# Block compression of a paged key/value cache: the pages of three sequences loaded by kind (keys, then values) instead of by halves

## The chip, the cores and the metric

The kernel runs on one core of a Trainium2 chip. The metric is the device time of one execution in microseconds (us), here the median of three timed runs. A second source is the profile of one execution, with a record of every instruction on the five engines: TensorE (PE, whose weight loads are listed apart as PEld), VectorE (DVE), ScalarE (ACT), GpSimd (POOL) and SyncE (SP). DMAs are issued from the queues of SP, ACT and POOL.

## The reference

The reference is one inference step of a hybrid decoder layer: a SwiGLU feed-forward half-step, a mixing step with two attention branches, and a second SwiGLU half-step, for one prompt of 1024 tokens and for eight sampled sequences of eight new tokens each, which have 4096 past tokens in a paged cache (32 pages of 128 tokens for each sequence, found through a page table). The change concerns one part of the mixing step, the compression of past keys and values into blocks of 64 tokens:

```python
def nsa_compress(kb, w1, b1, w2):
    hid = jax.nn.gelu(jnp.einsum('bnphd,pde->bnhe', kb, w1) + b1)
    return hid @ w2

def nsa_prepare(kv4, cmp_w1, cmp_b1, cmp_w2):
    B_, L = kv4.shape[:2]
    blocks = kv4.reshape(B_, L // NSA_BLOCK, NSA_BLOCK, 4, NSA_KV_HEADS, HD)
    ck = nsa_compress(blocks[:, :, :, 0], cmp_w1[0], cmp_b1[0], cmp_w2[0])
    cv = nsa_compress(blocks[:, :, :, 1], cmp_w1[1], cmp_b1[1], cmp_w2[1])
    ...
```

A block has 64 tokens (index `p`), two key/value heads (`h`) and 64 dimensions (`d`). The sum over `p` and `d` has 4096 terms with a weight of its own for keys (kind 0) and for values (kind 1). It runs for all pages of the eight sequences and for the prompt's own eight pages.

## The kernel before, in words

The program is a row of stages with a barrier of all engines between them. Around the change these are `gates` (attention gates and queries are read back from HBM, and the first pages are fetched ahead), two small stages (`lambda_scale`, `sign`), and `compress`. After `compress` come the selection and the attention of the sampled sequences, which need its results.

`compress` works in three rounds `g`. A round is a trio of three sequences, 96 pages; in the last round the third member is the prompt with eight pages of its own. A page is 128 tokens (the partitions) by 256 columns: 128 of keys and 128 of values, each two heads by 64 dimensions. A trio is cut in two halves (`c`), each 48 pages with keys and values; the buffer `pages` has a slot for each half. `load_pages` fetches the pages of one half in three shares, one on the queue of SP (share 0), one on ACT's (1), one on POOL's (2): 16 pages each, as a loop of two passes of eight, and every pass first reads eight page numbers from the table into registers (L880) and then issues eight DMAs (L883). A half's slot is filled again as soon as DVE has read all of it (`slot_filled`). The first half of round 0 is loaded in `gates`: behind twelve small DMAs on SP and on ACT, and ahead of the sigmoids on ACT and of one DMA on SP (L1690) for which the second sigmoid waits.

DVE turns a half into 8 slots (4 of keys, 4 of values) of 16 dimensions by 96 columns in `turned`, of which two are in flight (L1029). For each slot PE runs 16 fp32 products (L955), one dimension each: 128x128 weights (`w1`, which holds the weight of a dimension twice on its diagonal, for the two blocks of a page), 96 moving columns (48 pages by two heads). Every fp32 product is two weight loads and two MATMUL records in the trace. 64 products add up in PSUM; ACT then applies the GELU (L1003) and writes `hid`. On ACT the order is: weights, load of (0, second half), then for each half its two GELUs and the load of the same half of the next round; so a load on ACT stands behind GELUs, and GELUs behind a load. When both halves of a round are done, PE runs `project_blocks` (L966, L971) and DVE copies the blocks out.

Of the kernel before, what the change touches and what calls it, by code (L numbers as in the profile page):

```python
# [28 lines left out]
P = 128  # L29
# [427 lines left out]
NSA_H, KVH, GRP, HD, DIFF_H = 8, 2, 4, 64, 4  # L457
# [214 lines left out]
TILES = SEQ // P  # L672
# [193 lines left out]
PAGES = 32  # L866
BLK = 64
NBLK = 64
N_POOL = 320


TRIO = 3
CHUNK = TRIO * PAGES // 2


def load_pages(nc, G, eng, which, g, c, s):

    share, unroll = CHUNK // 3, 8
    with eng.Fori(0, share // unroll) as p:
        _, numbers = nc.values_load_multi_w_load_instructions(  # L880
            G.pt[0:1, bass.ds(g * (TRIO * PAGES) + c * CHUNK + s * share + p * unroll, unroll)], engines=[which], min_val=0, max_val=N_POOL - 1)
        for n, page in enumerate(numbers):
            eng.dma_start(G.pages[:, c, bass.ds(p * unroll + (s * share + n), 1), :, :, :].rearrange("t a k h d -> t (a k h d)"),  # L883
                          G.cache_nsa[bass.ds(page, 1), :, 0:2 * P].rearrange("a t n -> (a t) n")).then_inc(G.page_in[c][s], 16)


def compress(nc, G):
# [2 lines left out]

    trio, chunk, share = TRIO, CHUNK, CHUNK // 3
    rounds = (NB + 1) // trio
    npages = trio * PAGES
    with ExitStack() as ctx:
        def sb(name, shape, dt=F32):
            return ctx.enter_context(nc.sbuf_tensor(f"cp_{name}", shape, dt))
        w1 = G.w1
# [6 lines left out]
        turned = sb("turned", [P, 2, DIMS, chunk, KVH])  # L906
        sem = sem_maker(nc, ctx, "cp")
        cleared, weights_in = sem("cleared"), sem("weights_in")

# [3 lines left out]
        c_ready, c_copied = sem("c_ready"), sem("c_copied")  # L913
        block = ctx.enter_context(nc.Block())

        def load(eng, which, g, c, s):
            eng.wait_ge(cleared, 2)
            if g > 0:
                eng.wait_ge(slot_filled, ((g - 1) * 2 + c + 1) * 2 * parts)
            load_pages(nc, G, eng, which, g, c, s)  # L920

        @block.gpsimd
        def _(pool):
            pool.memset(w2k[:], 0.0).then_inc(cleared, 1)
            pool.memset(w2v[:], 0.0).then_inc(cleared, 1)

            load(pool, mybir.EngineType.Pool, 0, 1, 2)
            for g in range(1, rounds - 1):
                for c in range(2):
                    load(pool, mybir.EngineType.Pool, g, c, 2)  # L930
            load(pool, mybir.EngineType.Pool, rounds - 1, 0, 2)

            pool.wait_ge(slot_filled, (rounds - 1) * 4 * parts)
            pool.dma_start(pages[:, 1, share:share + TILES, :, :, :].rearrange("t a k h d -> t a (k h d)"),
                           G.nsa_p[:, 0:2 * P].rearrange("(a t) n -> t a n", t=P)).then_inc(page_in[1][2], 16)

        @block.sync
        def _(sp):
            load(sp, mybir.EngineType.SP, 0, 1, 0)
            for g in range(1, rounds):  # L940
                for c in range(2):
                    load(sp, mybir.EngineType.SP, g, c, 0)

        @block.tensor
        def _(pe):
            def hidden(g, c):
                for kind in range(2):
                    if g * 2 + c > 0:
                        pe.wait_ge(hid_done[kind], g * 2 + c)
                    for part in range(parts):  # L950
                        n = kind * parts + part
                        pe.wait_ge(slot_filled, (g * 2 + c) * (2 * parts) + n + 1)
                        for i in range(DIMS):
                            d = part * DIMS + i
                            mm = pe.matmul(G.ps[:, kind, 0:chunk * KVH], w1[:, kind, d, :], turned[:, n % 2, i, :, :].rearrange("p a h -> p (a h)"),  # L955
                                           start=(d == 0), stop=(d == HD - 1))
                        mm.then_inc(slot_used, 1)

            def project_blocks(g):
                pe.wait_ge(hid_done[0], g * 2 + 2)  # L960
# [6 lines left out]
                pe.wait_ge(hid_done[1], g * 2 + 2)  # L967
# [12 lines left out]
            hidden(rounds - 1, 0)  # L980
            hidden(rounds - 1, 1)
            project_blocks(rounds - 1)

        @block.scalar
        def _(act):
            act.wait_ge(cleared, 2)
            for kind in range(2):
                for half in range(2):
                    part = slice(half * HD, (half + 1) * HD)
                    for h in range(KVH):  # L990
                        dst = w2k[part, half, h, h * HD:(h + 1) * HD] if kind == 0 else w2v[part, half, :]
# [5 lines left out]
            def gelu(g, c):  # L997
                for kind in range(2):
                    act.wait_ge(weights_in, 16 * 8)
                    act.wait_ge(slot_used, (g * 2 + c) * (2 * parts) + (kind + 1) * parts)  # L1000
                    if g > 0:
                        act.wait_ge(c_ready, g)
                    act.activation(hid[:, kind, c * chunk:(c + 1) * chunk, :], G.ps[:, kind, 0:chunk * KVH].rearrange("p (a h) -> p a h", h=KVH),  # L1003
                                   ACT.Gelu_apprx_tanh, bias=b1[:, kind:kind + 1]).then_inc(hid_done[kind], 1)

            load(act, mybir.EngineType.Activation, 0, 1, 1)
            for g in range(rounds - 2):
                for c in range(2):
                    gelu(g, c)
                    load(act, mybir.EngineType.Activation, g + 1, c, 1)  # L1010
            gelu(rounds - 2, 0)
            load(act, mybir.EngineType.Activation, rounds - 1, 0, 1)
            gelu(rounds - 2, 1)
            for c in range(2):
                gelu(rounds - 1, c)

        @block.vector
        def _(dve):
            def turn_pages(g, c, last=False):

                for s in range(3):
                    dve.wait_ge(page_in[c][s], g * (16 * share) + (16 * share, 0, 16)[s if last else 0])
                for kind in range(2):
                    for part in range(parts):
                        n = kind * parts + part
                        before = (g * 2 + c) * (2 * parts) + n
                        if before >= 2:
                            dve.wait_ge(slot_used, before - 1)
                        dve.tensor_copy(turned[:, n % 2, :, :, :],  # L1029
                                                 pages[:, c, :, kind, :, part * DIMS:(part + 1) * DIMS].rearrange("p a h d -> p d a h")).then_inc(slot_filled, 1)  # L1030

            def keep_blocks(g):
                dve.wait_ge(c_ready, g + 1)
# [4 lines left out]
            for g in range(rounds):  # L1038
                turn_pages(g, 0)
                if g > 0:  # L1040
                    keep_blocks(g - 1)
                turn_pages(g, 1, g == rounds - 1)
            keep_blocks(rounds - 1)


# [1316 lines left out]
def step_kernel(nc, a):  # L2362
# [18 lines left out]
    with ExitStack() as ctx:  # L2381
# [33 lines left out]
        with ExitStack() as mix:  # L2415
# [13 lines left out]
            with ExitStack() as part:  # L2429
# [6 lines left out]
                with ExitStack() as loaded:  # L2436
                    chunk_sem = sem_maker(nc, loaded, "pages")
                    G.page_in = [[chunk_sem(f"page_in{c}_{s}") for s in range(3)] for c in range(2)]
                    G.pages = placer(loaded)("pages", [P, 2, CHUNK, 2, KVH, HD])
# [138 lines left out]
```

## Time and profile before

| what | value |
|---|---|
| time, median of 3 runs | 4077.1 us (4076.53 to 4081.79) |
| span of the profiled execution, first to last instruction | 4069.9 us |
| time of the median outside such a span | 7.2 us |
| `gates` on SP, from its first DMA to the end of its last | 1527.31 to 1551.73 us |
| PE in `compress`, first product to end of the last | 1573.04 to 1751.79 us |
| L955: MATMUL records, busy | 1536, 175.5 us |
| DVE copies of L1029 | 48 of 1.5 us |
| page DMAs (L883) on SP, POOL, ACT | 96, 80, 80 of 128 KB |

The profiler gives its execution no time of its own beside the span; the difference of 7.2 us is what lies around a span. All places in the trace are given in us from the span's start. In a timeline row "x16" is a run of 16 like instructions, and the time beside the start is that from the start of the first to the end of the last; a "q" at an engine's name marks its sequencer, which issues DMAs.

### The profile page before, as it was taken

To read this page: it belongs to the slowest core of one execution; us is meant where nothing else is said; L and a number is where in the kernel's file an instruction comes from. 1 tells how busy PE (TensorE), PEld (TensorE's weight loads), DVE (VectorE), ACT (ScalarE), POOL (GpSimd) and SP (SyncE) were. 2 spreads that over 40 slices of the span, in tenths; PEclk is the share of its full clock that TensorE was granted. 3 is DMA by queue.
4 is the path that set the end of the run, shared out by engine and by line. 5 is a ranking of instruction groups with operands and counts; after the bars stand their busy time and mean duration, and the time that the engine had idled before them with its cause. 6 is when DMAs were issued, how large, how long until landed. Compare 5 with 4: busy or idle time off the path is not lost. (4 is left out here: it accounts for less than half of the span.)

```text
span 4069.9 us, 64330 instructions
## 1 busy us (share of the span) xinstructions
PE 3478.7 (85%) x24226; PEld 3189.5 (78%) x24226; DVE 1608.1 (40%) x3437; ACT 1067.9 (26%) x2012; POOL 386.2 (9%) x506
## 2 busy tenths in 40 slices
PE   3999999974999935969889687999777599999995
PEld 3999999964999925956666465777776499999994
DVE  5332333353010102436665564555533432332325
ACT  3212122122111110024444354444322212221212
POOL 2000000013000003223333100000000200000001
PEclk7999999987999977989999899999888799999997
DMA  2111111102532256559999411000350111111111
GB/s 81 42 46 36 41 51 41 46 0 92 131 91 90 81 207 195 156 208 357 353 355 343 139 31 29 6 6 4 100 189 14 45 39 46 41 52 41 43 34 44
DMA packets 276424, 401.58 MB, mean 99 GB/s; under 512 B 32742, under 2 KB 205159, under 8 KB 276183
## 3 DMA queue, kind: packets, MB, share of 16 engines
q1 hardware_dynamic: 238198, 309.41, 23.5%
q0 software_dynamic: 24368, 79.26, 5.4%
q10 hardware_dynamic: 13680, 10.72, 0.9%
q8 instruction: 90, 1.47, 0.2%
q14 instruction: 88, 0.71, 0.1%
HBM read 356.04 MB, written 47.27 MB: 99 GB/s over the span
## 5 line engine op out<-in xcount | busy, mean ns | idle before, releaser
L423 PE MATMUL ps<-f_hh,f_wh 128*128 128x364 f32 x2112 | 696.0, 330 | 81.7 <-DVE f_wl L368 81.7
L423 PE MATMUL ps<-f_hl,f_wh 128*128 128x364 f32 x2112 | 695.7, 329 | 0.0
L423 PE MATMUL ps<-f_hh,f_wl 128*128 128x364 f32 x2112 | 695.5, 329 | 0.0
L423 PEld LDWEIGHTS ps<-f_hh,f_wh 128*128 128x128 f32 x2112 | 398.0, 188 | 83.0 <-issue 83.0
L423 PEld LDWEIGHTS ps<-f_hl,f_wh 128*128 128x128 f32 x2112 | 398.4, 189 | 0.0
L423 PEld LDWEIGHTS ps<-f_hh,f_wl 128*128 128x128 f32 x2112 | 398.3, 189 | 0.0
L368 DVE TENSOR_TENSOR f_wl<-f_raw,f_wh 128x1024 fp32r<-128x1024 f32 x132 | 157.2, 1220 | 506.0 <-ACT f_wh L342 495.4
L573 PE MATMUL ps<-pj_hh,pj_wh 128*128 128x364 f32 (+1 forms) x936 | 308.6, 330 | 52.3 <-DVE pj_wl L558 52.3
L443 PE MATMUL ps<-f_uh,f_wl 128*128 128x364 f32 x1056 | 348.1, 330 | 0.0
L443 PE MATMUL ps<-f_ul,f_wh 128*128 128x364 f32 x1056 | 346.1, 328 | 0.0
L443 PE MATMUL ps<-f_uh,f_wh 128*128 128x364 f32 x1056 | 345.5, 327 | 0.0
L398 DVE TENSOR_TENSOR f_f<-ps,f_f 128x1092 f32<-128x1092 f32 x176 | 228.1, 1296 | 267.6 <-PE ps L443 267.6
L573 PE MATMUL ps<-pj_hl,pj_wh 128*128 128x364 f32 (+1 forms) x936 | 308.5, 330 | 0.0
L573 PE MATMUL ps<-pj_hh,pj_wl 128*128 128x364 f32 (+1 forms) x936 | 308.4, 330 | 0.0
L342 ACT ACTIVATE f_wh<-f_raw 128x1024 fp32r<-128x1024 f32 x132 | 134.8, 1055 | 409.8 <-PE ps L443 409.2
L573 PEld LDWEIGHTS ps<-pj_hh,pj_wh 128*128 128x128 f32 (+1 forms) x936 | 174.7, 187 | 54.4 <-DVE pj_wl L558 52.9
L558 DVE TENSOR_TENSOR pj_wl<-pj_raw,pj_wh 128x1024 fp32r<-128x1024 f32 x39 | 47.8, 1226 | 423.7 <-ACT pj_wh L536 423.7
L955 PE MATMUL ps<-cp_turned,w 128*128 128x96 f32 x1536 | 175.5, 278 | 42.2 <-DMA cp_b<-cmp_b 42.2
L955 PEld LDWEIGHTS ps<-cp_turned,w 128*128 128x128 f32 x1536 | 175.0, 195 | 42.5 <-DMA cp_b<-cmp_b 42.4
L443 PEld LDWEIGHTS ps<-f_ul,f_wh 128*128 128x128 f32 x1056 | 198.8, 188 | 0.0
L443 PEld LDWEIGHTS ps<-f_uh,f_wl 128*128 128x128 f32 x1056 | 198.7, 188 | 0.0
L443 PEld LDWEIGHTS ps<-f_uh,f_wh 128*128 128x128 f32 x1056 | 198.2, 188 | 0.0
(375 smaller groups left out, 5622.0 us busy)
## 6 DMA issues: line engine op xcount, KB each, us to landing
dpage<-cache_diff_kv SPq DMA_DIRECT2D x256, 512.0 KB, 8.3
f_raw<-ffn_w SPq DMA_DIRECT2D x132, 512.0 KB, 4.3
npage<-cache_nsa_kv POOLq DMA_DIRECT2D x256, 128.0 KB, 6.0
z_scratch<-pj_z POOLq DMA_DIRECT2D x38, 546.0 KB, 3.2
pj_raw<-w_in SPq DMA_DIRECT2D x38, 512.0 KB, 4.2
pages<-cache_nsa_kv SPq DMA_DIRECT2D x96, 128.0 KB, 3.3
pages<-cache_nsa_kv POOLq DMA_DIRECT2D x80, 128.0 KB, 4.9
pages<-cache_nsa_kv ACTq DMA_DIRECT2D x80, 128.0 KB, 5.0
```

The costliest lines, as they stand in the source:

```text
L342: act.activation(wh[:, j % 3, :], raw[:, j % 3, :], ACT.Copy).then_inc(w_high, 1)
L368: dve.tensor_tensor(wl[:, j % 3, :], raw[:, j % 3, :], wh[:, j % 3, :].bitcast(F32), ALU.subtract).then_inc(w_split, 1)
L398: dve.tensor_tensor(acc, G.ps[:, s:s + NCH, 0:CH], acc, ALU.add).then_inc(down_added[o % 2], 1)
L423: last = pe.matmul(G.ps[:, s + c, 0:CH], w[a][:, j % 3, k * P:(k + 1) * P], h[b][:, k, c * CH:(c + 1) * CH], start=(k == 0 and n == 0), st ...
L443: last = pe.matmul(G.ps[:, s + c, 0:CH], w[a][:, (4 + m) % 3, o * P:(o + 1) * P], uu[b][:, m, c * CH:(c + 1) * CH], start=(m == 0 and n == ...
L558: dve.tensor_tensor(wl[:, j, :], raw[:, j, :], wh[:, j, :].bitcast(F32), ALU.subtract).then_inc(w_split[j], 1)
L573: last = pe.matmul(G.ps[0:cols, 3 * j + c, 0:CH], w[a][:, j, k * cols:(k + 1) * cols], h[b][:, k, c * CH:(c + 1) * CH], start=(k == 0 and ...
L955: mm = pe.matmul(G.ps[:, kind, 0:chunk * KVH], w1[:, kind, d, :], turned[:, n % 2, i, :, :].rearrange("p a h -> p (a h)"), start=(d == 0), ...
```

## The change

The pages of a trio are loaded by kind: slot 0 of `pages` takes the keys of all 96 pages, slot 1 the values. A DMA moves half a page (64 KB, rows of 512 bytes in place of 1 KB); a load is 32 of them on each queue in place of 16, four passes of the loop in place of two. The buffers keep their size. A load is released when all slots of its kind in the round before have been read. DVE turns a (round, kind) into 8 slots of 8 dimensions by 192 columns, still 1536 elements a partition. A product has 192 moving columns, and there are 384 products in place of 768; the six steps (round, half) become six steps (round, kind). The projection of round g moves behind the key products of round g + 1. ACT runs one GELU of 192 columns before each load instead of two of 96. The prompt's pages come by two DMAs, one of each kind. The load that stands in `gates` is now the keys of round 0: 32 DMAs on each queue.

```diff
-CHUNK = TRIO * PAGES // 2
-def load_pages(nc, G, eng, which, g, c, s):
-    share, unroll = CHUNK // 3, 8
-    with eng.Fori(0, share // unroll) as p:
+TRIO_PAGES = TRIO * PAGES
+def load_pages(nc, G, eng, which, g, kind, s):
+    unroll = 8
+    with eng.Fori(0, PAGES // unroll) as p:
         _, numbers = nc.values_load_multi_w_load_instructions(
...
-            eng.dma_start(G.pages[:, c, bass.ds(p * unroll + (s * share + n), 1), :, :, :].rearrange("t a k h d -> t (a k h d)"),
-                          G.cache_nsa[bass.ds(page, 1), :, 0:2 * P].rearrange("a t n -> (a t) n")).then_inc(G.page_in[c][s], 16)
+            eng.dma_start(G.pages[:, kind, bass.ds(p * unroll + (s * PAGES + n), 1), :, :].rearrange("t a h d -> t (a h d)"),
+                          G.cache_nsa[bass.ds(page, 1), :, kind * P:(kind + 1) * P].rearrange("a t n -> (a t) n")).then_inc(G.page_in[kind][s], 16)
...
-        DIMS = 16
+        DIMS = 8
...
-                eng.wait_ge(slot_filled, ((g - 1) * 2 + c + 1) * 2 * parts)
-            load_pages(nc, G, eng, which, g, c, s)
+                eng.wait_ge(slot_filled, ((g - 1) * 2 + kind + 1) * parts)
+            load_pages(nc, G, eng, which, g, kind, s)
...
-                            mm = pe.matmul(G.ps[:, kind, 0:chunk * KVH], w1[:, kind, d, :], turned[:, n % 2, i, :, :].rearrange("p a h -> p (a h)"),
+                        mm = pe.matmul(G.ps[:, kind, 0:npages * KVH], w1[:, kind, d, :], turned[:, part % 2, i, :, :].rearrange("p a h -> p (a h)"),
...
-            for g in range(rounds - 1):
+            hidden(0, 0)
+            hidden(0, 1)
+            for g in range(1, rounds):
                 hidden(g, 0)
+                project_blocks(g - 1)
                 hidden(g, 1)
-                project_blocks(g)
-            hidden(rounds - 1, 0)
-            hidden(rounds - 1, 1)
             project_blocks(rounds - 1)
...
+            load(act, mybir.EngineType.Activation, 0, 1, 1)
+            for g in range(rounds):
                 for kind in range(2):
...
+                    if g + 1 < rounds:
+                        load(act, mybir.EngineType.Activation, g + 1, kind, 1)
...
-            for g in range(rounds - 2):
-                for c in range(2):
-                    gelu(g, c)
-                    load(act, mybir.EngineType.Activation, g + 1, c, 1)
```

On PE the products of the six steps stand like this in the program before (first five rows of the stage; `cp_turned` is what DVE turned, `w` the weights, `cp_hid` the GELU's output):

```order
L955 MATMUL ps<-cp_turned,w 128x96 x256
L966 MATMUL ps<-cp_hid,cp_w2k 128x96 x4
L971 MATMUL ps<-cp_w2v,cp_hid 32x64 x12
L955 MATMUL ps<-cp_turned,w 128x96 x256
L966 MATMUL ps<-cp_hid,cp_w2k 128x96 x4
```

and like this in the changed one:

```order
L951 MATMUL ps<-cp_turned,w 128x192 x192
L962 MATMUL ps<-cp_hid,cp_w2k 128x96 x4
L967 MATMUL ps<-cp_w2v,cp_hid 32x64 x12
L951 MATMUL ps<-cp_turned,w 128x192 x128
L962 MATMUL ps<-cp_hid,cp_w2k 128x96 x4
```

The first projection has moved from behind two steps of 128 products to behind three steps of 64, and every product is twice as wide.

On ACT a GELU stands between two loads; before, around the load of (1, second half) (a loop's body is listed once, `ISA` is a register instruction, `TENSOR_LOAD pt` the fetch of page numbers):

```order
L879 COMPARE_AND_BRANCH
L1003 ACTIVATE cp_hid<-ps,cp_b 128x96 x2
L879 UNCONDITIONAL_BRANCH
L879 ISA
L880 TENSOR_LOAD pt
L880 ISA x16
L883 ISA
L883 REGISTER_ALU
L883 DMA pages<-cache_nsa_kv 128x256
```

and in the changed kernel around the load of (1, values):

```order
L879 COMPARE_AND_BRANCH
L1000 ACTIVATE cp_hid<-ps,cp_b 128x192
L879 UNCONDITIONAL_BRANCH
L879 ISA
L880 TENSOR_LOAD pt
L880 ISA x16
L883 ISA x2
L883 DMA pages<-cache_nsa_kv 128x128
```

The order of GELU and load is the same; the body of the loop has the same number of DMAs, each of half the columns, and for values a second `ISA` where a `REGISTER_ALU` stood. The loop runs four times in place of two.

## Rows read from the trace of the kernel before

**Rows 1.** The page's first line: span and instructions.
```profile
span 4069.9 us, 64330 instructions
```
**Rows 2.** Stretches of the stage: busy time of each engine, granted clock, DMA share, GB/s.
```profile
1530.00:1556.00 26.00, 0.81 (x8) 0.69 (x7) 1.28 (x5) 1.84 (x3) 8.75 (x16) 0.50 0.85 255
...
1573.00:1580.00 7.00, 6.96 (x33) 6.96 (x34) 0.00 (x0) 0.00 (x0) 2.96 (x6) 0.51 1.03 338
1580.00:1705.00 125.00, 125.00 (x1152) 124.63 (x1152) 51.86 (x36) 4.02 (x9) 37.49 (x53) 1.00 0.64 201
1705.00:1752.00 47.00, 47.00 (x424) 47.00 (x423) 18.73 (x14) 1.15 (x4) 0.00 (x0) 1.00 0.01 4
```
**Rows 3.** Groups of instructions, 1527 to 1757 us: busy, mean ns, idle before, releaser.
```profile
L1029 DVE COPY cp_turned<-pages 128x1536 f32<-128x1536 f32 x48 | 72.1, 1504 | 110.8 <-PE ps L955 110.0 <-PEq L55 0.8
```
**Rows 4.** PE's timeline in the stage: start, us, instruction.
```profile
1573.04 27.14 PE L955 MATMUL ps<-cp_turned,w 128*128 128x96 f32 x212 [42.23 <-DMA cp_b<-cmp_b]
...
1635.32 57.41 PE L955 MATMUL ps<-cp_turned,w 128*128 128x96 f32 x512
...
1694.38 57.41 PE L955 MATMUL ps<-cp_turned,w 128*128 128x96 f32 x512
```
**Rows 5.** PE's timeline elsewhere: fp32 products of 128 columns, then the next instruction.
```profile
2567.16 1.95 PE L1842 MATMUL ps<-pn_v,pn_sT 128*128 128x128 f32 x16
2568.95 0.60 PE L1817 MATMUL ps<-pn_k,pn_q 128*128 128x256 f32 x2
```
**Rows 6.** PE, fp32 products of 364 columns: timeline; then durations min/median/max in ns.
```profile
904.80 2.00 PE L245 MATMUL ps<-f_f,ones 128*128 128x364 f32 x6
...
L245 PE MATMUL ps<-f_f,ones x48: 469/469/973, 898.7 to 920.7; 128*128 128x364 f32 x48
```
**Rows 7.** SP's timeline in `gates`.
```profile
1530.78 4.23 SPq L1674 DMA_DIRECT2D gates_s<-z_scratch  x12
1538.64 12.31 SPq L883 DMA_DIRECT2D pages<-cache_nsa_kv  x16
1551.18 0.55 SPq L1690 DMA_DIRECT2D gates_s<-gates_s  x1
```
**Rows 8.** ACT's timeline in `compress`.
```profile
1568.23 1.32 ACTq L995 DMA_DIRECT2D cp_b<-cmp_b  x2
1572.38 12.23 ACTq L883 DMA_DIRECT2D pages<-cache_nsa_kv  x16
1590.88 1.28 ACT L1003 ACT_TABLE_LOAD   x1 [30.48 <-PE ps L955]
...
1605.19 0.34 ACT L1003 ACTIVATE cp_hid<-ps,cp_b 128x96 f32<-128x96 f32 x1 [12.67 <-PE ps L955]
1607.99 12.22 ACTq L883 DMA_DIRECT2D pages<-cache_nsa_kv  x16
```
**Rows 9.** POOL's timeline in `compress`; in brackets idle time and what ended it.
```profile
1568.16 0.54 POOL L883 DMA_DIRECT2D pages<-cache_nsa_kv  x1 [3.78 <-issue]
...
1602.87 5.47 POOL L883 DMA_DIRECT2D pages<-cache_nsa_kv  x8 [20.08 <-issue]
1610.80 6.67 POOL L883 DMA_DIRECT2D pages<-cache_nsa_kv  x8 [2.47 <-issue]
```
**Rows 10.** Durations of single DMA issues, ns min/median/max, and of the loop's register instruction.
```profile
L883 SPq FUSED_REGOPS  x96: 74/74/108, 1538.4 to 1703.8; - x96
...
L883 SPq DMA_DIRECT2D pages<-cache_nsa_kv x96: 337/342/1498, 1538.6 to 1704.0; - x96
...
L883 POOL DMA_DIRECT2D pages<-cache_nsa_kv x80: 538/538/1828, 1531.0 to 1675.1; - x80
...
L1674 SPq DMA_DIRECT2D gates_s<-z_scratch x12: 302/306/389, 1530.8 to 1534.7; - x12
```
**Rows 11.** DMA issues, 1440 to 1800 us: KB each, median us to landing.
```profile
pages<-cache_nsa_kv POOLq DMA_DIRECT2D x80, 128.0 KB, 4.9
pages<-cache_nsa_kv ACTq DMA_DIRECT2D x80, 128.0 KB, 5.0
...
gates_s<-z_scratch SPq DMA_DIRECT2D x12, 0.2 KB
```

More of the change, by code:

```diff
@@ L914, in compress, with load @@
         block = ctx.enter_context(nc.Block())
-        def load(eng, which, g, c, s):
+        def load(eng, which, g, kind, s):
             eng.wait_ge(cleared, 2)
             if g > 0:
-                eng.wait_ge(slot_filled, ((g - 1) * 2 + c + 1) * 2 * parts)
-            load_pages(nc, G, eng, which, g, c, s)
+                eng.wait_ge(slot_filled, ((g - 1) * 2 + kind + 1) * parts)
+            load_pages(nc, G, eng, which, g, kind, s)
         @block.gpsimd
@@ L928, in _ @@
             for g in range(1, rounds - 1):
-                for c in range(2):
[L930 to L935, printed above, removed]
+                for kind in range(2):
+                    load(pool, mybir.EngineType.Pool, g, kind, 2)
+            for kind in range(2):
+                pool.wait_ge(slot_filled, ((rounds - 2) * 2 + kind + 1) * parts)
+                pool.dma_start(pages[:, kind, 2 * PAGES:2 * PAGES + TILES, :, :].rearrange("t a h d -> t a (h d)"),
+                               G.nsa_p[:, kind * P:(kind + 1) * P].rearrange("(a t) n -> t a n", t=P)).then_inc(page_in[kind][2], 16)
         @block.sync
@@ L940, in _, with hidden @@
             for g in range(1, rounds):
-                for c in range(2):
-                    load(sp, mybir.EngineType.SP, g, c, 0)
+                for kind in range(2):
+                    load(sp, mybir.EngineType.SP, g, kind, 0)
         @block.tensor
         def _(pe):
[L946 to L954, printed above, removed]
-                            mm = pe.matmul(G.ps[:, kind, 0:chunk * KVH], w1[:, kind, d, :], turned[:, n % 2, i, :, :].rearrange("p a h -> p (a h)"),
-                                           start=(d == 0), stop=(d == HD - 1))
-                        mm.then_inc(slot_used, 1)
+            def hidden(g, kind):
+                if g > 0:
+                    pe.wait_ge(hid_done[kind], g)
+                for part in range(parts):
+                    pe.wait_ge(slot_filled, (g * 2 + kind) * parts + part + 1)
+                    for i in range(DIMS):
+                        d = part * DIMS + i
+                        mm = pe.matmul(G.ps[:, kind, 0:npages * KVH], w1[:, kind, d, :], turned[:, part % 2, i, :, :].rearrange("p a h -> p (a h)"),
+                                       start=(d == 0), stop=(d == HD - 1))
+                    mm.then_inc(slot_used, 1)
             def project_blocks(g):
-                pe.wait_ge(hid_done[0], g * 2 + 2)
+                pe.wait_ge(hid_done[0], g + 1)
                 if g > 0:
@@ L966, in project_blocks @@
                         pe.matmul(keys, w2k[:, half, h, :], hid[:, 0, :, h], start=(h == 0), stop=(h == KVH - 1))
-                pe.wait_ge(hid_done[1], g * 2 + 2)
+                pe.wait_ge(hid_done[1], g + 1)
                 for s in range(trio):
@@ L1002, in gelu @@
                         act.wait_ge(c_ready, g)
-                    act.activation(hid[:, kind, c * chunk:(c + 1) * chunk, :], G.ps[:, kind, 0:chunk * KVH].rearrange("p (a h) -> p a h", h=KVH),
+                    act.activation(hid[:, kind, :, :], G.ps[:, kind, 0:npages * KVH].rearrange("p (a h) -> p a h", h=KVH),
                                    ACT.Gelu_apprx_tanh, bias=b1[:, kind:kind + 1]).then_inc(hid_done[kind], 1)
-            load(act, mybir.EngineType.Activation, 0, 1, 1)
-            for g in range(rounds - 2):
-                for c in range(2):
-                    gelu(g, c)
-                    load(act, mybir.EngineType.Activation, g + 1, c, 1)
@@ L1011, in _, with turn_pages @@
[L1011 to L1015, printed above, removed]
+                    if g + 1 < rounds:
+                        load(act, mybir.EngineType.Activation, g + 1, kind, 1)
         @block.vector
         def _(dve):
-            def turn_pages(g, c, last=False):
+            def turn_pages(g, kind):
                 for s in range(3):
[L1022 to L1030, printed above, removed]
+                    arrived = (g + 1) * 16 * PAGES
+                    if s == 2 and g == rounds - 1:
+                        arrived = g * 16 * PAGES + 16
+                    dve.wait_ge(page_in[kind][s], arrived)
+                for part in range(parts):
+                    before = (g * 2 + kind) * parts + part
+                    if before >= 2:
+                        dve.wait_ge(slot_used, before - 1)
+                    dve.tensor_copy(turned[:, part % 2, :, :, :],
+                                    pages[:, kind, :, :, part * DIMS:(part + 1) * DIMS].rearrange("p a h d -> p d a h")).then_inc(slot_filled, 1)
@@ L1041, in _ @@
                     keep_blocks(g - 1)
-                turn_pages(g, 1, g == rounds - 1)
+                turn_pages(g, 1)
             keep_blocks(rounds - 1)
@@ L2438, in step_kernel @@
                     G.page_in = [[chunk_sem(f"page_in{c}_{s}") for s in range(3)] for c in range(2)]
-                    G.pages = placer(loaded)("pages", [P, 2, CHUNK, 2, KVH, HD])
+                    G.pages = placer(loaded)("pages", [P, 2, TRIO_PAGES, KVH, HD])
                     gates(nc, G)
```

10 lines of the change are left out of this document (4 added, 6 removed).

## The prediction

> **What bounds the kernel now.** I first read the page: the span is 4069.9 us [rows 1], and the three timed runs have a median of 4077.1 us, so about 7 us lie around a span. A change that is added to the span is added to the median. The stages stand one behind the other, so what counts is when `compress` ends. I then read the stretches of that stage [rows 2]: from 1580 to 1752 us PE is busy without a break at the full granted clock, while DVE, ACT and POOL are idle for more than half of the time, and the DMA share is 0.64 at first and 0.01 at the end. The third view, the groups, says who waits: DVE's 48 copies of 1.5 us wait 110 us for PE [rows 3]. So the stage is bound by PE and by nothing else. Its timeline gives the price of a product: 512 records in 57.41 us, that is 0.112 us each, two for a product [rows 4].
>
> Behind this stands a second limit that costs nothing yet. ACT issues a load of 16 page DMAs from the end of its last weight DMA (1568.23 + 1.32 = 1569.55) to 1584.61, 15.1 us [rows 8]. PE needs 29 us for a half (256 records of 0.112), so the load has room. The change moves both numbers.
>
> **What PE gains.** The products shrink from 1536 records to 768, each with 192 columns. 96 columns cost 0.112 us [rows 4], and 128 cost the same, (2568.95 - 2567.16) / 16 = 0.112 [rows 5]; so 96 stand on a floor. 364 columns cost (2.00 - 0.47) / 5 = 0.306 us [rows 6], 0.84 ns a column. By that price 192 columns cost 0.161 us; I take 0.162. A step of 128 records lasts 20.7 us, and all six 124 us in place of 172: 48 us less, if PE is fed.
>
> The floor could also be a rounding up to 128 columns; then 192 would cost 0.224 us and PE would gain nothing. 364 columns at 0.306, and not at 3 x 0.112 = 0.336, speak against it. The Trainium skill ("TensorE: Matmul & The Clock Gate", section "LDWEIGHTS") gives a weight load columns / 1.2 in ns, 107 ns for 128, whatever moves; by that rule the floor is the weight load and the price of 192 columns is that of the row, and the trace's 0.112 us agrees with it. With rounding the sum below would be 16 us higher.
>
> **What the loads cost.** A load is now 32 DMAs on each queue, of half the size. The price of an issue does not hang on the size: SP takes 0.342 us for 128 KB and 0.306 us for 0.2 KB, POOL 0.538 us [rows 10, 11]. The passes of the loop, with their fetch of page numbers, double as well. So a load doubles:
> - ACT: 2 x 15.06 = 30.1 us, by the rows of a load into the second slot. For values a second register instruction replaces a shorter one. Such an instruction takes 0.074 us [rows 10]; I add 0.06 us for each DMA, 1.9 us (bounds 0 and 3.8), so 32.0 us. For keys from 1605.19 to 1620.21 [rows 8] twice: 30.0 us.
> - POOL: the first fetch of 3.78 us, eight and eight DMAs in 1610.80 + 6.67 - 1602.87 = 14.60, a fetch of 2.47, and 14.60 again [rows 9]: 35.5 us for keys, 37.4 us for values.
>
> Moved bytes are no limit: 96 x 64 KB at 338 GB/s [rows 2] need 19 us. Rows of 512 bytes may be slower than that, but not by the half that it would take.
>
> **The sum along the path.** All times count from the span's start.
> - `gates`: SP issues its 16 pages from 1530.78 + 4.23 = 1535.01 to 1550.95, and the DMA for which the last sigmoid waits stands behind them [rows 7]. Another 16 pages put it 15.9 us later, and the barrier with it. Nothing hides this: PE does nothing else in that stretch (0.81 us of 26, [rows 2]). **+15.9 us** for all that follows; PE then starts `compress` at 1588.9.
> - POOL's loads of `compress` begin at 1568.16 - 3.78 + 15.9 = 1580.3 and follow one another without a wait, since their slots are free by then: values of round 0 to 1617.7, keys of round 1 to 1653.2, values of round 1 to 1690.6. The landing takes 4.9 us [rows 11], DVE's first copy 1.5 [rows 3], so PE starts on (1, values) at 1697.
> - PE has waited before that: (0, keys) ends at 1613 and (0, values) begins at 1624, ends at 1648, (1, keys) runs from 1660 to 1684. In the start of the stage, after 42 us of idle time, 33 records ran in 7 us at a granted clock of 0.51 (1.2 GHz) where the full clock (2.4 GHz) would have passed 62 [rows 2, 4]: 3.2 us lost. The waits are now 11 to 14 us. That such a pause lowers the clock is likely (1530 to 1556, with eight products, is at 0.50 too [rows 2]); I add 3.2 us to each step behind a wait (bounds 0 and 3.2). So (1, values) ends at 1697.1 + 20.7 + 3.2 = 1721.0.
> - ACT's load of the last values stands in its queue behind the GELU of (1, values), and this behind PE. ACT itself would be free at 1716 (32.0 + 30.0 + 32.0 + 30.0 us of loads from 1585.4, the table load of 1.3 and 5 us of waiting for the step before). So it begins at 1721.4 (the GELU is 0.34 us for 96 columns, I take 0.4) and ends at 1753.4. Landing 5.0, DVE 1.6: PE begins the last step at 1760.0 and ends it at 1760.0 + 20.7 + 3.2 = 1783.9.
> - Before, PE ended there at 1694.38 + 57.41 = 1751.8 [rows 4]. GELU, projection and copies behind it are the same. **+32 us** in all.
>
> Free edits: the copies of DVE keep their 1536 elements, and a slot of PE takes 16 x 0.162 = 2.6 us, which covers 1.5 us; uncovered they would cost 1 us a slot. The projection one step later lets PE pass on without the GELU; that would save a wait of about 1 us each time, but PE waits for pages there anyhow. POOL's second DMA for the prompt's pages (under 1 us) ends long before the last load.
>
> **The rivals.**
> - *Issues shrink with the bytes* (faster). If a load still took about 19 us, PE would set the pace again: 48 us less, and about 10 us given back, because ACT's load begins behind a GELU and its landing and first copy make 19 + 6.5 + 0.4 = 26 us against PE's step of 20.7, once in each of two rounds. That gives 4039 us. It speaks for it that single issues took up to 1.5 and 1.8 us [rows 10] while the DMA share was high, so a part is back pressure. Against it stands the median of 0.34 us for any size. The Trainium skill ("DMA: Bandwidth & Descriptors", section "Issuing engines are not separate DMA queues") says that all three queues run on the same 16 engines and that the time to initiate a DMA is usually small beside the DMA; by that rule this rival would hold, but the trace disagrees, 15.1 us for 16 issues. The load time on the path is 15.9 + 37.4 + 35.5 + 37.4 + 32.0 = 158 us; the change gains only if that shrinks by more than a fifth. Chance 0.08; something between, within 8 us of no change, 0.05.
> - *POOL is not the last.* If its loads take no longer than ACT's, (1, values) begins 9 us earlier and ACT's queue alone sets the end: 4100 us; with shorter landings of 3 us and no loss of clock 4090. POOL's long issues (1.8 us against 0.54) could vanish. Chance 0.22.
> - *192 columns are charged as 256.* Each step costs 8 us more, two of them on the path: 4125 us. Chance 0.12.
> - *The sum holds*: 4077.1 + 32 = 4109 us, own range 4102 to 4117. Chance 0.53.
>
> **The numbers.** I predict 4109 us. The range goes from 4090 (the second rival with its bounds) to 4122 (into the third) and leaves out the first. A measurement tells 0.2%, some 8 us, from no change. Faster by more than that 0.08, within it 0.05, slower 0.87.
>
> **What would show it.** PE's records of the products about 0.162 us apart, and four waits of some 9 to 15 us between steps, released by pages or DVE; 32 issues in a row on ACT over some 30 us, with a GELU that is late behind them; POOL busy issuing from 1580 to 1690; SP's last DMA of `gates` near 1567; the end of the products near 1784. The prediction is wrong if issues of 64 KB are clearly shorter than 0.34 us or if the records stand 0.22 us apart.

## The result, and the profile after

The changed kernel takes 4087.46 us (median of 9 runs, 4084.0 to 4092.74), the kernel before 4077.1 us (9 runs beside it, 4073.71 to 4083.46). The ratio is 1.0026, with a 95% interval of 1.0016 to 1.0035: slower by some 10.6 us (6.5 to 14.3), where 32 were predicted. The direction and most of the mechanism were right, the size was off by a factor of about three, and the time lies 2.5 us below the predicted range.

The page of the changed kernel begins:

```profile
span 4088.3 us, 64335 instructions
...
PE 3448.4 (84%) x23458; PEld 3159.9 (77%) x23458; DVE 1608.0 (39%) x3437; ACT 1066.3 (26%) x2006; POOL 417.0 (10%) x555
```

This profiled execution took 4089.83 us, so 1.5 us lie outside its span, and not the 7 us that were read from a median and the span of another execution. The group of the products, in a list of groups from 1580 to 1770 us (busy time, mean of one in ns, idle time before them and what ended it):

```profile
L951 PE MATMUL ps<-cp_turned,w 128*128 128x192 f32 x768 | 138.1, 346 | 94.0 <-DMA cp_b<-cmp_b 53.5 <-DVE cp_turned L1018 40.5
```

The products are busy for 138.1 us in place of 175.5: 37 us less work. But PE now waits 40.5 us for DVE's copies between the steps; before it waited for nothing there [rows 4]. The 53.5 us are the wait for the stage itself, 42.23 before. PE's timeline shows both, step by step (start, duration, in brackets the idle time before and its releaser):

```profile
1584.98 22.68 PE L951 MATMUL ps<-cp_turned,w 128*128 128x192 f32 x128 [53.45 <-DMA cp_b<-cmp_b]
1617.30 23.57 PE L951 MATMUL ps<-cp_turned,w 128*128 128x192 f32 x128 [9.64 <-DVE cp_turned L1018]
1648.68 23.23 PE L951 MATMUL ps<-cp_turned,w 128*128 128x192 f32 x128 [7.82 <-DVE cp_turned L1018]
...
1684.41 22.44 PE L951 MATMUL ps<-cp_turned,w 128*128 128x192 f32 x128 [10.82 <-DVE cp_turned L1018]
1711.75 22.43 PE L951 MATMUL ps<-cp_turned,w 128*128 128x192 f32 x128 [4.90 <-DVE cp_turned L1018]
...
1743.20 23.75 PE L951 MATMUL ps<-cp_turned,w 128*128 128x192 f32 x128 [7.33 <-DVE cp_turned L1018]
```

Before, three rounds ran from 1573.04 to 1751.8 with no break [rows 4]. Now each of the five later steps waits 5 to 11 us, and the last ends at 1743.20 + 23.75 = 1766.95, 15.2 us later. DVE, which releases PE, is itself released by pages, in its own timeline:

```profile
1615.77 2.86 DVE L1018 COPY cp_turned<-pages 128x1536 f32<-128x1536 f32 x2 [11.78 <-DMA pages<-cache_nsa_kv]
1647.07 2.85 DVE L1018 COPY cp_turned<-pages 128x1536 f32<-128x1536 f32 x2 [9.87 <-DMA pages<-cache_nsa_kv]
1682.80 2.84 DVE L1018 COPY cp_turned<-pages 128x1536 f32<-128x1536 f32 x2 [8.35 <-DMA pages<-cache_nsa_kv]
1710.15 2.85 DVE L1018 COPY cp_turned<-pages 128x1536 f32<-128x1536 f32 x2 [6.95 <-DMA pages<-cache_nsa_kv]
1741.59 2.86 DVE L1018 COPY cp_turned<-pages 128x1536 f32<-128x1536 f32 x2 [4.87 <-DMA pages<-cache_nsa_kv]
```

And the pages are late because the queues that issue them hardly rest. SP's sequencer issues all its five loads of the stage without waiting for a slot, to 1580.83 + 159.08 = 1739.91:

```profile
1580.83 159.08 SPq L883 DMA_DIRECT2D pages<-cache_nsa_kv  x160
```

ACT's timeline (a "q" marks its sequencer):

```profile
1617.35 25.51 ACTq L883 DMA_DIRECT2D pages<-cache_nsa_kv  x32
1643.10 0.42 ACT L1000 ACTIVATE cp_hid<-ps,cp_b 128x192 f32<-128x192 f32 x1 [27.21 <-issue]
1645.96 27.82 ACTq L883 DMA_DIRECT2D pages<-cache_nsa_kv  x32
1674.04 0.42 ACT L1000 ACTIVATE cp_hid<-ps,cp_b 128x192 f32<-128x192 f32 x1 [30.52 <-PE ps L967]
...
1706.94 0.42 ACT L1000 ACTIVATE cp_hid<-ps,cp_b 128x192 f32<-128x192 f32 x1 [32.48 <-PE ps L951]
1709.79 28.87 ACTq L883 DMA_DIRECT2D pages<-cache_nsa_kv  x32
```

A load is 32 issues over 25.5 to 28.9 us, and from one GELU to the end of the load 27 to 31 us; PE's step is 22 to 24 us. The GELU at 1643.10 stands behind a load ("issue": the engine waited for nothing that the profile shows, its own sequencer was issuing) and starts as soon as it is through. POOL's timeline, with the loads of (1, keys) and (1, values) from 1613.30 to 1680.11, and then the prompt's pages:

```profile
1616.25 5.67 POOL L883 DMA_DIRECT2D pages<-cache_nsa_kv  x8 [2.95 <-issue]
1624.20 6.37 POOL L883 DMA_DIRECT2D pages<-cache_nsa_kv  x8 [2.28 <-issue]
1632.15 6.23 POOL L883 DMA_DIRECT2D pages<-cache_nsa_kv  x8 [1.58 <-issue]
1640.09 5.04 POOL L883 DMA_DIRECT2D pages<-cache_nsa_kv  x8 [1.71 <-issue]
1648.14 0.54 POOL L883 DMA_DIRECT2D pages<-cache_nsa_kv  x1 [3.02 <-issue]
...
1679.57 0.54 POOL L883 DMA_DIRECT2D pages<-cache_nsa_kv  x1 [0.18 <-issue]
1680.22 0.91 POOL L932 DMA_DIRECT2D pages<-nsa_kv_prompt  x1
```

In `gates`, on SP, where [rows 7] show 16 page DMAs in 12.31 us, and the copy of the bits behind them at 1551.18:

```profile
1539.57 27.56 SPq L883 DMA_DIRECT2D pages<-cache_nsa_kv  x32
1567.34 0.55 SPq L1679 DMA_DIRECT2D gates_s<-gates_s  x1
```

The page DMAs from 1440 to 1800 us, KB each and median us from issue to landing (5.0 on ACT and 4.9 on POOL before, [rows 11]):

```profile
pages<-cache_nsa_kv ACTq DMA_DIRECT2D x192, 64.0 KB, 2.5
...
pages<-cache_nsa_kv POOLq DMA_DIRECT2D x128, 64.0 KB, 2.8
```

### The profile page after: what moved, and what is told of

The parts are those of the page before. It is cut to its first block and busy times, and to the rows that moved or that the text cites. A ratio compares the mean times of both kernels' runs of the same rounds, so it can differ in the third digit from the quotient of the medians.

```text
span 4088.3 us, 64335 instructions
## 1 busy us (share of the span) xinstructions
PE 3448.4 (84%) x23458; PEld 3159.9 (77%) x23458; DVE 1608.0 (39%) x3437; ACT 1066.3 (26%) x2006; POOL 417.0 (10%) x555
## 5 line engine op out<-in xcount | busy, mean ns | idle before, releaser
L951 PE MATMUL ps<-cp_turned,w 128*128 128x192 f32 x768 | 138.1, 346 | 94.0 <-DMA cp_b<-cmp_b 53.5
L951 PEld LDWEIGHTS ps<-cp_turned,w 128*128 128x128 f32 x768 | 136.4, 205 | 95.2 <-DMA cp_b<-cmp_b 53.6
```

Source lines behind the costliest of these rows:

```text
L951: mm = pe.matmul(G.ps[:, kind, 0:npages * KVH], w1[:, kind, d, :], turned[:, part % 2, i, :, :].rearrange("p a h -> p (a h)"), start=(d == ...
```

## The experiments

Offsets are starts of PE's six steps from the first one, in us. In the changed kernel they are 0, 32.3, 63.7, 99.4, 126.8 and 158.2. Each ratio is to the kernel before, run on the same chip, with its 95% interval.

**Is it the bytes or the issues?** The first run halves the bytes of each DMA in rounds 1 and 2 (one of the two heads, rows of 256 bytes), and so leaves half of the input of these rounds out; the number of DMAs stays.

```diff
+            heads = KVH if g == 0 else 1
-            eng.dma_start(G.pages[..., :, :] ..., G.cache_nsa[..., kind * P:(kind + 1) * P] ...)
+            eng.dma_start(G.pages[..., 0:heads, :] ..., G.cache_nsa[..., kind * P:kind * P + heads * HD] ...)
```

> The changed kernel, with every page DMA of rounds 1 and 2 cut to one of the two heads (128 rows of 256 bytes in place of 512; the other head keeps the data of round 0, so that part of the input is left out): as many issues, half the bytes. If the loads are bound by issuing (a load is 27 to 31 us on ACT, 32 to 35 us on POOL), the steps of PE begin where they do in the changed kernel: 4087 us, at most 3 us less, because landings get shorter than 2.5 us. If they are bound by the bytes that the 16 DMA engines move, the waits of 5 to 11 us before the four last steps go: some 25 us less, 4062 us.

4087.09 us (7 runs), ratio 1.0032 (1.0020 to 1.0045). ACT's timeline of this kernel:

```profile
1616.59 25.30 ACTq L884 DMA_DIRECT2D pages<-cache_nsa_kv  x32
...
1644.98 27.66 ACTq L884 DMA_DIRECT2D pages<-cache_nsa_kv  x32
```

The loads last what they lasted (25.51 and 27.82), with half of the bytes; only the landing falls, from 2.5 to 1.9 us. The time on the path is the issuing; the bytes have next to no part in it.

The second run halves the number of DMAs in rounds 1 and 2 instead (16 of 64 KB for each queue; half of the pages of these rounds is left out):

```diff
-    with eng.Fori(0, PAGES // unroll) as p:
+    with eng.Fori(0, (PAGES if g == 0 else PAGES // 2) // unroll) as p:
...
```

> The changed kernel, with 16 in place of 32 page DMAs on each queue in the loads of rounds 1 and 2 (two passes of the loop; the other half of the pages keeps the data of round 0, so that part of the input is left out): half the issues, half the bytes, as in the run with half rows. If issuing bounds the loads, a load takes 14 to 17 us and hides behind a step of PE of 21 us, the waits before the last four steps shrink from 5 to 11 us to 0 to 2 us: 4060 us. If bytes bound them, it gives the same as the run with half rows.

4056.21 us (5 runs), ratio 0.9954 (0.9937 to 0.9970). ACT's and then PE's timeline:

```profile
1618.27 11.26 ACTq L883 DMA_DIRECT2D pages<-cache_nsa_kv  x16
```

```profile
1618.03 44.67 PE L951 MATMUL ps<-cp_turned,w 128*128 128x192 f32 x256 [9.70 <-DVE cp_turned L1018]
...
1666.75 43.52 PE L951 MATMUL ps<-cp_turned,w 128*128 128x192 f32 x256 [2.36 <-DVE cp_turned L1018]
...
1714.32 21.04 PE L951 MATMUL ps<-cp_turned,w 128*128 128x192 f32 x128 [2.37 <-DVE cp_turned L1018]
```

Two steps now run on end (x256), and the last one ends at 1735.36. The two runs move the same number of bytes in rounds 1 and 2; they differ by 31 us. That settles the first question: it is the count of issues, with the fetches and the loop that go with them. Half the DMAs are also half the rows for the 16 DMA engines to move, but these are not full in the changed kernel (a share of 0.73 in the stretches from 1612 to 1642 further down), and with one fetch for a load, below, as many DMAs of the same rows are issued in 17.13 us.

**What does the doubling cost by itself?** The kernel before, with two DMAs of 64 KB for each page, keys and values apart, and nothing else changed but the counts that DVE waits for:

```diff
-            eng.dma_start(G.pages[:, c, ..., :, :, :] ..., G.cache_nsa[..., 0:2 * P] ...)
+            for kind in range(2):
+                eng.dma_start(G.pages[:, c, ..., kind, :, :] ..., G.cache_nsa[..., kind * P:(kind + 1) * P] ...)
...
```

> The kernel before, with each page fetched by two DMAs (keys, then values; rows of 512 bytes) in place of one; halves, products of 96 columns and the fetch of 8 page numbers for every pass (two passes) stay. It is the doubling of the issues alone, without PE's gain and without the doubled fetches. By issuing alone: gates ends some 7 us later (16 more issues of 0.56 us on SP, less a shorter landing behind them), and in the stage a load of about 24 us on ACT still fits beside a half of 29 us: PE runs without a break and the time is 4084 us. If rows of 512 bytes are slow in themselves, PE waits between the halves too: 4092 us or more.

4078.45 us (10 runs), ratio 1.0010 (1.0001 to 1.0020). ACT's and PE's timelines:

```profile
1613.46 21.74 ACTq L884 DMA_DIRECT2D pages<-cache_nsa_kv  x32
```

```profile
1579.58 59.58 PE L956 MATMUL ps<-cp_turned,w 128*128 128x96 f32 x512 [47.81 <-DMA cp_b<-cmp_b]
...
1699.87 57.41 PE L956 MATMUL ps<-cp_turned,w 128*128 128x96 f32 x512
```

A load of 32 issues over 21.74 us is hidden by halves of 29 us, and PE runs without a break; what is left is the later start in `gates` (1579.58 in place of 1573.04). So inside the stage doubled issues are harmful only together with the shorter steps of PE; the whole costs some 4 us (0.4 to 8), where 7 were expected. The same 32 DMAs take less here than in the changed kernel; 16 page numbers are fetched for them, in two passes, and not 32 in four.

**What is there to gain at most?** The changed kernel with no page loads in rounds 1 and 2 except the prompt's (their input is round 0's):

```diff
             if g > 0:
-                eng.wait_ge(slot_filled, ((g - 1) * 2 + kind + 1) * parts)
+                return
...
```

> The changed kernel without the loads of rounds 1 and 2 (all rounds use the pages of round 0, only the prompt's pages are still loaded; that part of the input is left out): what PE's wider products are worth when nothing is waited for. After the second step the four last steps follow one another: 20.7 us each and two projections of 1.9 us, so the products end near 1728 us in place of 1767: 4048 us. If 192 columns cost more when they are not interrupted by waits, or if DVE's copies become the bound, it is less of a gain.

4060.02 us (7 runs), ratio 0.9961 (0.9947 to 0.9974); 4048 was expected for a PE that is always fed. The stage starts at 1583.9, so the later start in `gates` remains, as expected. The products end at 1711.46 + 22.72 = 1734.18, where 1728 was expected; the rest of the 12 us lies outside the products. One cause in the stage is that the step of values behind a projection starts late, by DVE's timeline and PE's:

```profile
1661.56 0.36 DVE L1023 COPY ckT<-ps 128x192 f32<-128x192 f32 x1 [5.39 <-PE ps L967]
1661.83 0.54 DVE L1024 COPY cv<-ps 64x384 f32<-64x384 f32 x1
1662.30 2.83 DVE L1018 COPY cp_turned<-pages 128x1536 f32<-128x1536 f32 x2
```

```profile
1663.89 43.52 PE L951 MATMUL ps<-cp_turned,w 128*128 128x192 f32 x256 [2.37 <-DVE cp_turned L1018]
...
1711.46 22.72 PE L951 MATMUL ps<-cp_turned,w 128*128 128x192 f32 x128 [2.37 <-DVE cp_turned L1018]
```

DVE waits 5.39 us for the projection (`keep_blocks` stands ahead of the copies for the values in its program), and PE then waits 2.37 us for the first of these copies. The prediction called the later projection free; with pages out of the way it would cost 2.4 us in each of two rounds. In the changed kernel pages come last at these places, and so this costs nothing.

**Is the moved projection part of the loss?** The changed kernel with the projection put back behind both steps of its round:

```diff
-            hidden(0, 0)
-            hidden(0, 1)
-            for g in range(1, rounds):
+            for g in range(rounds):
                 hidden(g, 0)
-                project_blocks(g - 1)
                 hidden(g, 1)
-            project_blocks(rounds - 1)
+                project_blocks(g)
```

> The changed kernel with the block projection of a round where it stood before, behind the value products of its own round. If PE waits for pages at these places anyhow, the move is worth nothing: 4087 us within 2 us. If the move saves PE a wait for the value GELU, which stands behind a load in ACT's queue, undoing it costs 2 us or more in each of two rounds: 4091 us or more.

4087.37 us (10 runs), ratio 1.0028 (1.0018 to 1.0037), the same as the change; offsets 0, 32.2, 64.0, 99.5, 127.2, 157.6. The move is worth nothing, as predicted.

**Which part of a load can go?** First the fetch of page numbers. In the changed kernel each pass of eight reads them into registers one after the other, 147 ns for each in the trace at L880, before the first DMA of the pass. One pass of 32:

```diff
-    unroll = 8
+    unroll = 32
```

> The changed kernel with one pass of 32 pages in each load in place of four passes of 8: as many DMAs and as many page numbers, three table reads and loop ends less (0.55 us for the read, about 0.3 us around it). If the loads' issue time sets the pace, each load is some 2.6 us shorter on ACT and SP, on the path five times (gates and four loads): 4074 us. If the waits before the steps come from landing or bytes, the time stays at 4087 us.

4073.07 us (10 runs), ratio 0.9993 (0.9984 to 1.0003): the loss is gone, 14 us less than the change. Offsets 0, 32.3, 61.1, 91.7, 114.7, 144.7. ACT's last load:

```profile
1698.56 0.42 ACT L1000 ACTIVATE cp_hid<-ps,cp_b 128x192 f32<-128x192 f32 x1 [28.53 <-PE ps L951]
1708.29 17.13 ACTq L883 DMA_DIRECT2D pages<-cache_nsa_kv  x32
```

From the GELU's end to the last issue it takes 1725.42 - 1698.98 = 26.4 us, in place of 1738.66 - 1707.36 = 31.3. Most of the fetch is still there: 9.3 us ahead of the first DMA, in place of 2.4 us ahead of the first pass and 3.0 ahead of each of the three others, 11.4 in all. The 32 issues follow each other in 17.13 us, in place of 19.9 without the fetches between them. So 2.1 of the 4.9 us come off the fetches and the loop, and 2.8 off the DMAs, which stand 0.53 us apart in place of 0.62.

Then the share of the queues. POOL has only the prompt's two DMAs in the last round, in which SP and ACT load 32 pages of each kind; here it takes the last 8 of both:

```diff
+HELP = 8
...
 for kind in range(2):
-    pool.wait_ge(slot_filled, ((rounds - 2) * 2 + kind + 1) * parts)
+    for s in range(2):
+        load(pool, mybir.EngineType.Pool, rounds - 1, kind, s, PAGES - HELP, HELP)
...
-    load(sp, mybir.EngineType.SP, g, kind, 0)
+    load(sp, mybir.EngineType.SP, g, kind, 0, 0, PAGES - HELP * (g == rounds - 1))
...
-    load(act, mybir.EngineType.Activation, g + 1, kind, 1)
+    load(act, mybir.EngineType.Activation, g + 1, kind, 1, 0, PAGES - HELP * (g + 1 == rounds - 1))
...
```

> The changed kernel, in which POOL, that has only the prompt's pages to load in the last round, takes over 8 pages of SP's and 8 of ACT's in both loads of that round: 24, 24 and 16 issues in place of 32, 32 and none. If ACT's and SP's issues set the last two steps, the last load is 7 us shorter and PE's last step begins about 7 us earlier: 4080 us. If the last steps are bound by something else (bytes, DVE), nothing changes.

4078.44 us (10 runs), ratio 1.0006 (0.9997 to 1.0015): 9 us less than the change. Offsets 0, 33.1, 63.9, 100.0, 123.1, 150.7: the first four stand as they were, the last two come 4 and 8 us earlier.

**A version that beats both.** One fetch of 32, POOL's help, and the projection put back (so that `keep_blocks` does not hold the copies back once pages come earlier):

> The three edits of the runs beside it together: one pass for a load, POOL helping in the last round, the projection behind its own round. By issue times the gains add up: some 13 us from the fetches and 6 from the last round, so 4068 us, below the kernel before (about 4075 us in these series). If PE becomes the bound in between, 4065 us is the floor that the kernel without reloads has shown near 4060.

4066.7 us (11 runs), ratio 0.9977 (0.9968 to 0.9986): some 9 us faster than the kernel before. Offsets 0, 32.3, 61.3, 90.9, 115.6, 140.3. PE's timeline:

```profile
1698.35 21.07 PE L953 MATMUL ps<-cp_turned,w 128*128 128x192 f32 x128
1723.09 23.97 PE L953 MATMUL ps<-cp_turned,w 128*128 128x192 f32 x128 [3.67 <-DVE cp_turned L1019]
```

PE still waits for pages in most steps, and the stage still starts 9.7 us later than before (1582.74 against 1573.04). In the traces the products end 4.7 us earlier than before (1723.09 + 23.97 = 1747.06); the ratio puts the gain at 9.4 us (5.7 to 13).

**Does the kernel before gain by the same means?** Its 16 page numbers fetched in one pass:

```diff
-    share, unroll = CHUNK // 3, 8
+    share, unroll = CHUNK // 3, 16
```

> The kernel before, with the 16 page numbers of a load fetched in one pass instead of two of 8. Theory (its loads in the compression lie behind TensorE's steps of some 29 us, and only the loads of the prompt, ahead of the copy of the gates' bits, are on the path): about 1 to 1.5 us shorter, 4074 to 4076 beside 4075 to 4077, not to be told from before. Rival (the fetches of the loads cost the kernel before as much as they cost the changed one, which gained 14 us by one fetch of 32): 4063 to 4070.

4073.47 us (10 runs), ratio 0.9996 (0.9987 to 1.0006). Nothing that can be measured: its loads are hidden, and PE runs without a break (1634.09 + 57.41, as in [rows 4]). POOL's share was not run on it; PE has no wait there that it could shorten. So the gain of the combined version is put down to its wider products, which are worth something only when the loads are cheap enough to feed them.

**And with the projection one step later in the combined version?** This is the combined version with the changed kernel's order of the projection; as in the runs before, POOL takes 8 of the 32 pages of a load of each queue, a quarter and not half.

> The combined version (one fetch of 32, POOL takes half of the last load of the other two queues) with the projection one step later, as in the change. Theory (once pages no longer come last, VectorE's copies that wait for the projection stand ahead of the copies for the next step of values): up to 2.7 us later in each of the two rounds where TensorE does not wait for pages, 4067 to 4071 beside 4066.7 for the combined version. Rival (pages still come last at those steps, so the order of the projection costs nothing): 4066 to 4067.

4068.7 us (11 runs), ratio 0.9984 (0.9975 to 0.9993), not to be told from the combined version's 0.9977 (the intervals overlap). DVE's timeline says why the cost that showed without loads is nearly absent:

```profile
1667.46 0.36 DVE L1027 COPY ckT<-ps 128x192 f32<-128x192 f32 x1 [5.40 <-PE ps L969]
1667.73 0.54 DVE L1028 COPY cv<-ps 64x384 f32<-64x384 f32 x1
1672.58 2.83 DVE L1022 COPY cp_turned<-pages 128x1536 f32<-128x1536 f32 x2 [4.31 <-DMA pages<-cache_nsa_kv]
```

In the first of the two places DVE is done with the blocks at 1668.27 and waits 4.31 us more for pages; in the second it waits 1.45 us more. So by the trace pages still come last, as the rival had it. The time itself lies in the range of the theory, 2 us above the rival's, and cannot tell the two.

## Why the prediction was wrong in size, point by point

The prediction's sum went along one chain, and the trace of the changed kernel has the same chain, link by link, up to the last pages, where a queue that the sum leaves out is later by half a us (below). What each link was said to last or when it was said to be, and what was measured (us):

| link | predicted | measured | difference |
|---|---|---|---|
| POOL's loads of `compress` begin | 1580.3 | 1577.8 | -2.5 |
| its three loads | 37.4 + 35.5 + 37.4 = 110.3 | 35.5 + 31.8 + 35.0 = 102.3 | -8.0 |
| landing and first copy, PE starts on (1, values) | 6.4 | 4.3 | -2.1 |
| step (1, values) and its GELU | 24.4 | 22.9 | -1.5 |
| ACT's load of the last values | 32.0 | 31.3 | -0.7 |
| landing and first copy | 6.6 | 4.5 | -2.1 |
| last step | 23.9 | 23.75 | -0.2 |
| end of the products | 1783.9 | 1766.95 | -17.0 |

**The failed step is the size of two terms, POOL's load in "What the loads cost" and the landing in the sum; the clock adds a smaller part, and one queue is missing.**

- *POOL's load.* The prediction strung the rows of before end to end: "eight and eight DMAs in 1610.80 + 6.67 - 1602.87 = 14.60, a fetch of 2.47, and 14.60 again" [rows 9], with the first fetch 35.5 us for keys. But in the same rows a pass begins 7.93 us behind the one before (1602.87, 1610.80), and a pass that is stretched does not delay the next one. In (1, keys) of the changed kernel passes of 5.67, 6.37 and 6.23 us are followed by gaps of 2.28, 1.58 and 1.71 us, so that a pass begins every 7.95 us, and four of these are the 31.8 us of the load. For values a pass begins every 8.7 to 9.0 us, and did every 8.74 and 8.89 before. So a pass costs the same with half the bytes, and the sum counted the stretch of a pass and the gap behind it as if they added up. Over three loads that is 8 us, the largest share of the miss. The prediction's second rival ("POOL's long issues (1.8 us against 0.54) could vanish") is not how it came about: the longest still take 1.55 us in (1, keys) and 1.82 us in (1, values).
- *The landing.* 4.9 and 5.0 us were taken from DMAs of 128 KB [rows 11]; with 64 KB it is 2.8 and 2.5 us. It stands on the path at two places, 4 us together. In `gates` the copy of the bits landed 4.0 us behind its issue before (1551.73 to 1555.73, the sigmoid that waits for it), and lands 1.2 us behind it now (1567.89 to 1569.09); this is most of why the stage starts at 1585.0 and not at 1588.9. (PE's start behind the issue of the biases `cp_b`, for which it waits, falls from 3.5 to 2.1 us as well.)
- *The clock.* 3.2 us were added to each step behind a wait, of bounds 0 and 3.2. A step in the fetch-of-32 run that follows 0.33 us of idle time lasts 21.04 us; those behind waits of 5 to 11 us last 22.4 to 23.75, so 1.4 to 2.7 are lost. (Behind 2.3 to 2.4 us of idle time a step took 21.04 us in two runs and 22.72 in a third.) The granted clock shows it, in stretches around the second step of the changed kernel (busy times of the engines, then the granted clock):

```profile
1612.00:1622.00 10.00, 4.71 (x15) 4.71 (x16) 2.86 (x2) 1.70 (x2) 6.74 (x10) 0.51 0.73 192
1622.00:1642.00 20.00, 18.86 (x115) 18.57 (x113) 9.00 (x6) 0.00 (x0) 13.78 (x19) 0.99 0.73 206
```

After 9.64 us of idle time PE runs at 0.51 (1.2 GHz) until about 1622, and then at 0.99 (2.4 GHz).

- *SP's queue, which the sum leaves out.* The sum has ACT's load of the last values, behind the GELU, release the last step. By the landings in the trace ACT's last page is there at 1741.11 and SP's at 1741.56, and DVE's copy starts at 1741.59: the last step waits for SP, whose five loads follow one another without a wait for anything. By these landings an earlier load on ACT alone would have gained 0.45 us and no more. SP's page is the later one in the run with half the bytes too (1739.07 against 1738.85) and in the one with the projection put back (1740.29 against 1740.13). The table's last links are ACT's and hold to that half us. SP's pages are also the last ones for (2, keys), a fifth wait where four were predicted.

**What was right.**

- *The price of an issue does not hang on the size.* Half the bytes changed no load of ACT in rounds 1 and 2 by more than 0.6 us; half the issues took 31 us out. The rival in which they shrink, 4039 us, was not seen; the run with half the issues (4056) shows what shorter loads would have given. The Trainium skill ("DMA: Bandwidth & Descriptors", section "Issuing engines are not separate DMA queues") calls the time to initiate a DMA usually small beside the DMA. For one DMA the trace agrees, an issue of 0.35 us on ACT beside a landing of 2.5 us; but a row of 32 with its fetches takes 25.5 to 28.9 us, and that is what PE waits for here.
- *ACT's load*: 27.0 us for keys (30.0 predicted), 31.3 for values (32.0).
- *The price of a product*: 21.04 us for 128 records of 192 columns is 0.164 us each with the latency of the last one, 0.162 predicted. The rival of 0.224 us is out.
- *POOL is last for (1, values)*: its load ends at 1680.11, SP's at 1674.88 and ACT's at 1645.96 + 27.82 = 1673.78. The rival that put ACT's queue alone in charge is out, though its landing of 3 us was the better size. Its 4090 us come nearest to the measured time, but by another way: POOL's loads were 8 us shorter in all and still the last.
- *`gates`*: +15.9 us predicted. SP's copy ends at 1567.89 in place of 1551.73, 16.2 later (0.8 of it is an earlier difference of the two executions). The doubled load did cost what it was said to; the faster landings gave 2.8 and 1.4 back.
- *The free edits*: copies and prompt DMAs are covered, and the later projection is worth nothing. That it hid a cost of its own was not seen ahead.

**From the stage to the time.** The products end 15.2 us later in the two profiled executions, of which 0.8 us stand ahead of `gates`; the times differ by 10.6 us (6.5 to 14.3). The 14.4 us of the trace stand just above that interval. What comes behind the products lasts 2317.1 to 2320.3 us in the traces of the kernel before and its two variants and 2316.9 to 2325.2 us in the other nine, so executions differ by 8 us there without a change. What the remaining difference of a few us is stays open. Where the gain of 37 us of PE work went is settled: 40.5 us of waits for pages inside the stage, and 12 us of a later start.

## What to carry to other kernels

A wider product is worth its saving only if what feeds it keeps up: compare the new step of the bound engine with the period of each queue that feeds it (here 21 to 24 us against 27 to 35), and count DMA issues and register fetches in that period, not bytes. When a DMA is halved, keep the price of its issue, read from the start of one pass of the loop to the start of the next and not from passes and gaps added up, but do not keep its landing. Sum up every queue that feeds the bound engine, not only the one that looks last. If the count of issues can't be lowered, fetch the numbers for all of a load at once and give idle queues a share: this turned a loss of 10.6 us into a gain of 9.

## What the runs showed of the hardware that was not expected

- On ACT's and POOL's queues landing fell with the size of the DMAs in flight: 4.9 to 5.0 us at 128 KB, 2.5 to 2.8 at 64 KB, 1.9 to 2.2 at 32 KB, while the time of 32 issues on ACT did not (25.3 to 28.9 us at 64 and at 32 KB).
- The same issues packed closer land later: with one fetch of 32 the 64-KB DMAs take 3.8 us on ACT and 4.5 on POOL to land, against 2.5 and 2.8. From 1622 to 1642 us the DMA share is then 1.01 at 262 GB/s, against 0.73 at 206 in the changed kernel. So the DMA engines are the next limit behind the issues, and a lower one with rows of 512 bytes than with the 1 KB of before, 338 GB/s at a share of 1.03 [rows 2].
- A loop pass of eight page DMAs spends longer around its DMAs than on them: an issue lasts 0.35 us on ACT (median), 32 of them 11.4 to 12.6 us in sum, but with their fetches they take 27.0 to 31.3 us, 0.84 to 0.98 us for a page.
